# Turning four key tiles by square blocks of 32 on VectorE instead of on TensorE

### Which function is being tuned?

```python
h = rmsnorm(x, norm_g)
q, k, v, g_a, f_pre, cb, cc, ch, g_c = jnp.split(h @ w_in, SPLIT_POINTS, axis=-1)
q = rmsnorm(q.reshape(b, n, N_HEADS, HEAD_DIM), q_g)
k = rmsnorm(k.reshape(b, n, N_HEADS, HEAD_DIM), k_g)
s = jnp.einsum('bqhd,bkhd->bhqk', q, k) * ATTN_SCALE
s = jnp.where(k_pos[None, :] <= q_pos[:, None], s + decay, NEG)
p = jax.nn.softmax(s, axis=-1)
...
out = x + jnp.concatenate([rmsnorm(att, att_g) * silu(g_a),
                           rmsnorm(z, conv_g) * silu(g_c)], axis=-1) @ w_out
```

### What does the change do?

The keys of tiles 3 to 6 are turned on VectorE: at the end of a tile's turn of the loop, 16 transposes of 32 partitions by 4 x 32 elements go from `kn` to `k_side`, a buffer on chip of 128 x 4 x 128 that lies where `neg_ct` is put later. `kt_high` and `kt_low` of these tiles read `k_side` in place of bank 5. TensorE keeps the turns of tiles 0, 1, 2 and 7; waits that kept bank 5 free for the other tiles go.

```diff
+        k_side = region(spot[0])[0]("k_side", [P, CJ, P], F32)
...
+        BLOCKWISE = range(3, LAST)
...
             def kt_high(p):
...
-                bank = ps[:, 5, :].rearrange("p (j n) -> p j n", j=CJ)
+                bank = k_side[:, :, :] if p in BLOCKWISE else ps[:, 5, :].rearrange("p (j n) -> p j n", j=CJ)
...
+            def turn_blocks(p):
+
+                src = kn[:, p % 2, :].rearrange("p (j n) -> p j n", j=CJ)
+                dve.wait_ge(k_taken, 2 * p + 2)
+                dve.wait_ge(kt_low_made, p)
+                for to in range(0, P, QUAD):
+                    for at in range(0, P, QUAD):
+                        ins = dve.transpose(k_side[to:to + QUAD, :, at:at + QUAD], src[at:at + QUAD, :, to:to + QUAD])
+                ins.then_inc(k_turned, 1)
+
             def kt_low(p):
...
-                bank = ps[:, 5, :].rearrange("p (j n) -> p j n", j=CJ)
+                bank = k_side[:, :, :] if p in BLOCKWISE else ps[:, 5, :].rearrange("p (j n) -> p j n", j=CJ)
...
                 take_block(b + 2)
+                if p in BLOCKWISE:
+                    turn_blocks(p)
...
-                    pe.wait_ge(kt_low_made, p)
+                    pe.wait_ge(kt_low_made, min(p, 3))
...
-                pe.wait_ge(kt_low_made, 4)
+                pe.wait_ge(kt_low_made, 3)
...
-                pe.wait_ge(kt_low_made, 5)
...
-                pe.wait_ge(kt_low_made, 6)
...
-                if p == 5:
-                    pe.wait_ge(sample_c_taken_act, 1)
-                elif p == 6:
-                    pe.wait_ge(sample_exp_made, 2)
-                turn_k(0 if p == 2 else p - 1)
+                if p <= BLOCKWISE[0]:
+                    turn_k(0 if p == 2 else p - 1)
...
             own(17)
-            turn_k(LAST - 1)
```

### What did one profiled run look like?

One profiled execution on the slowest core, in us unless ns is written; L12 is line 12 of the kernel. 1 busy time (PEld: TensorE's weight loads), 2 busy tenths in 40 slices (PEclk: granted clock), 3 DMA queues, 4 the chain that ended last, 5 costly groups with the idle time before them and its releaser, 6 DMA issues.

```text
span 208.6 us, 3886 instructions; the slowest of 8 cores (205.8 to 208.6 us)
## 1 busy us (share of the span) xinstructions
PE 199.5 (96%) x1569; PEld 190.9 (92%) x1569; DVE 106.9 (51%) x260; ACT 92.8 (44%) x171; POOL 14.9 (7%) x34
## 2 busy tenths in 40 slices
PE   8399899899999999999999999999999999999994
PEld 8199799899999999999988999989999889889993
DVE  0382592744518443489542064212466769769542
ACT  2464642754481640343140826403648277535500
POOL 4000600000000000000000000120012000000033
PEclk9759999999999999999999999999999999999999
DMA  5999796599927255341607992139557994000003
GB/s 119 281 270 309 228 246 247 170 284 309 341 71 238 65 199 201 101 152 60 255 38 224 270 358 90 71 108 280 218 165 215 273 332 143 3 0 0 3 0 110
DMA packets 12673, 36.76 MB, mean 176 GB/s; under 512 B 1776, under 2 KB 3952, under 8 KB 12656
## 3 DMA queue, kind: packets, MB, share of 16 engines
q1 hardware_dynamic: 12656, 36.53, 55.7%
HBM read 35.15 MB, written 1.37 MB: 175 GB/s over the span
## 4 chain that ended last, share of the span: by engine, by line
PE 79%; DMA 12%; ACT 3%; DVE 2%; POOL 2%; SPq 1%; issue 1%; POOLq 0%; ACTq 0%
PE ps L1238 20%; PE ps L1197 11%; PE ps L1199 11%; PE ps L1198 11%; PE ps L1483 7%; DMA xo<-in_x_own 4%; DMA xt<-in_x_rows 4%; PE ps L1469 4%; PE ps L1458 4%; DMA xr<-in_x_tiles 3%; PE ps L1228 2%; POOL scratch L787 2%; PE ps L1438 1%; ACT xt L551 1%; PE ps L1347 1%; PE ps L1440 1%
## 5 line engine op out<-in xcount | busy, mean ns | idle before, releaser
L1197 PE MATMUL ps<-w_hi,xh 128*128 128x320 f32 (+1 forms) x192 | 64.5, 336 | 4.4 <-DVE xh L835 3.5
L1198 PE MATMUL ps<-w_lo,xh 128*128 128x320 f32 (+1 forms) x192 | 62.4, 325 | 0.0
L1199 PE MATMUL ps<-w_hi,xh 128*128 128x320 f32 (+1 forms) x192 | 62.3, 324 | 0.0
L1197 PEld LDWEIGHTS ps<-w_hi,xh 128*128 128x128 f32 x192 | 37.0, 193 | 5.7 <-DVE w_lo L840 4.7
L1198 PEld LDWEIGHTS ps<-w_lo,xh 128*128 128x128 f32 x192 | 37.0, 192 | 0.0
L1199 PEld LDWEIGHTS ps<-w_hi,xh 128*128 128x128 f32 x192 | 37.0, 192 | 0.0
L1238 PE MATMUL ps<-ho,w_raw 128*128 128x140 f32 (+1 forms) x224 | 29.0, 282 | 0.0
L1238 PEld LDWEIGHTS ps<-ho,w_raw 128*128 128x128 f32 x224 | 28.2, 189 | 0.0
L1238 PE MATMUL ps<-ho,ring 128*128 128x140 f32 (+1 forms) x160 | 20.5, 283 | 0.0
L1238 PEld LDWEIGHTS ps<-ho,ring 128*128 128x128 f32 x160 | 20.0, 189 | 0.0
L840 DVE SCALAR_TENSOR_TENSOR w_lo<-w_raw,small_f,w_hi 128x1032 fp32r<-128x1032 f32 (+2 forms) x9 | 10.6, 1174 | 15.6 <-ACT w_hi L544 15.5
(11 more groups left out here) (213 smaller groups left out, 270.8 us busy)
## 6 DMA issues: line engine op xcount, KB each, us to landing
w_raw<-in_w_blocks SPq DMA_DIRECT2D x18, 512.0 KB, 7.2
ring<-in_w_blocks SPq DMA_DIRECT2D x14, 512.0 KB, 7.8
w_raw<-in_w_kvf SPq DMA_DIRECT2D x8, 516.0 KB, 7.8
xt<-in_x_rows SPq DMA_DIRECT2D x8, 512.0 KB, 7.1
outs<-in_w_outs SPq DMA_DIRECT2D x8, 512.0 KB, 10.9
xr<-in_x_tiles SPq DMA_DIRECT2D x6, 512.0 KB, 6.5
xr<-in_x_tiles SPq DMA_DIRECT2D x2, 384.0 KB, 8.6
xo<-in_x_own SPq DMA_DIRECT2D x1, 568.0 KB, 9.1
```

The source lines that it names most:

```text
L1197: pe.matmul(out, a_hi, b_hi_, start=first, stop=False)
L1198: pe.matmul(out, a_hi, b_lo_, start=False, stop=False)
L1199: return pe.matmul(out, a_lo, b_hi_, start=False, stop=last)
```

### How long did it take before?

| what | before |
|---|---|
| time, median of 3 | 210.15 us |
| the profiled execution: time, span of its slowest core | 210.44 us, 208.6 us |
| spans of the 8 cores | 205.8 to 208.6 us |
| busy: TensorE matmul, VectorE, ScalarE, GpSimd | 199.5, 106.9, 92.8, 14.9 us |
| granted clock of TensorE, mean of a core | 0.982 to 0.992 |
| chain that ended last: TensorE, DMA, ScalarE, VectorE | 79%, 12%, 3%, 2% |

### What was predicted before the run?

The prediction took TensorE to bound the kernel where the change acts: 210.15 - 1.76 (4 x 0.44) = 208.4 us, with a little given back to later waits, so 208.5 us expected, between 207.9 and 209.7 us.

### Did it help?

The edit saved 0.81% of the run time.

The changed kernel takes 208.57 us (median of 5 runs, 208.39 to 209.19) where the kernel before takes 210.15 us (209.9 to 210.75): 1.58 us less. The ratio is 0.9919, with a 95% interval of 0.9902 to 0.9935, which is 1.37 to 2.06 us of 210.15.

What follows compares the result with a forecast made beforehand.

Steps and rivals of the forecast that it cites:

- TensorE is the bound: From the first whole chunk on, the chain runs along TensorE alone; removing four transpose groups, 0.44 us each, saves 1.76 us.
- to later waits: A little of the 1.76 us saved is given back to later waits: 208.5 us expected after 208.4.
- The waits that went with the transposes: Waits taken away with the transposes of tiles 3 to 6 were not waited at; no saving counted for them.
- VectorE's price for a transpose: 64 transposes on VectorE, estimated from small instructions of 0.24 and 0.30 us: 3.9 to 4.8 us a tile, 16 to 19 in all.
- VectorE's added work stays off the chain: VectorE, half idle, takes 16 to 19 us more work for tiles 3 to 6, and nothing reaches the chain.
- ScalarE gets the turned keys about when it used to: ScalarE gets the turned keys about when TensorE used to hand them over; the rest moves along with TensorE.
- The slack of VectorE: Tightest at tile 4: block taken 2.4 us later, about 10 us left; at 1.2 us a transpose, about 212.3 us.

### Why was the prediction right?

The main cause is TensorE's own instruction stream: it sets the end, and the 16 transposes taken out of it were 4 x 0.44 = 1.76 us of it. With the transposes put back on TensorE, where nothing reads them, and VectorE still turning the keys, the kernel took 1.0005 of its old time (0.9985 to 1.0025): the gain was gone. In the traces the same stretch of TensorE's work lasted 124.87 us before, 123.15 us after and 124.88 us with the unread transposes.

- TensorE is the bound, and what a group of transposes costs is its step in the chain that ended last. Right: 1.76 us forecast, 1.72 us in the traces, 1.58 us (1.37 to 2.06) in the measured time; 208.5 us forecast, 208.57 us measured. That the times agree within 0.1 us is in part luck: the interval is about 0.35 us wide to either side, and the little that the forecast gave back "to later waits" is no wait in the trace, where TensorE waits for no engine from 72 us on. The record of one of these transposes is 273 ns long, but they overlap, and four take 0.44 us of the stream. Whoever had added up records would have forecast 16 x 0.273 = 4.4 us. The Trainium skill (TensorE: Matmul & The Clock Gate, Part 4: PE-mode transpose) states about 275 ns for one of bf16 in a kernel's context; the record here, of float32, agrees with it at 273 ns, and the cost to the stream was two fifths of that, 0.11 us.
- The waits that went with the transposes (mainly for PSUM bank 5 to be free) cost nothing. Right: with all of them put back and the transposes still away, the ratio was 0.9911 (0.9888 to 0.9935), and the stretch 123.14 us. With the later keys this was close: at tile 4 the wait would have ended 0.2 us before TensorE came, where the kernel before had 3.3 us.
- VectorE's price for a transpose. Too low: 0.24 to 0.30 us for one, 3.9 to 4.8 us for a tile and 16 to 19 us in all were forecast from the nearest small instructions; it was 303 ns of busy time for one, 5.05 us for a tile and 20.2 us for the four, 0.316 us from one start to the next.
- VectorE's added work stays off the chain. Right: with 15 of every 16 of VectorE's transposes left out (the keys then stay unturned), VectorE was busy 107.6 instead of 125.7 us, the stretch was 123.15 us again, and the ratio was 0.9932 (0.9904 to 0.996), no faster than the change.
- ScalarE gets the turned keys about when it used to. Nearly: for tile 4 it began at 103.78 us, after 102.67 us before, having idled 3.0 us for VectorE. It then still idled 1.4 us for TensorE before its next square, so the delay was swallowed there.
- The slack of VectorE, and with it the price at which the kernel would turn slower. This step failed. The forecast took tile 4 alone: 10 us left there, room for 16 transposes at up to 0.96 us each. At that one place the 10 us were real (the block was taken at 104.92 us and its bank needed at 115.07 us). But with each tile turned twice, that is 0.63 us for each of the 16 places, far below 0.96, the kernel took 1.0144 of the time before (1.0101 to 1.0188), and TensorE stood 3.8 us at three other places: 0.8 us for the norm of the next tile's keys, 1.3 us for a copy of the sample's weights, 1.7 us for the sample's output. In that kernel VectorE's lateness went on from tile to tile: the root of the queries, behind tile 3's turn, began at 94.58 us in place of 91.52, and tile 4's turn ended only at 111.85 us. So the slack that counts is the smallest over all that VectorE hands on later, not that of the instruction right behind the new work; at the copy of the sample's weights the changed kernel had 4.3 us of it. That the time came out right in spite of this is luck as far as the slack goes: the true price, 5.05 us a tile, still fits, and 10.1 us does not. Where between the two the limit lies was not measured.

By engine, the exchange looks bad: 5.05 us of VectorE for 0.44 us of TensorE. The Trainium skill (VectorE: DVE Perf Modes, The three transpose paths and Rules for kernel authors) says that VectorE turns only blocks of 32 x 32 and that a whole 128 x 128 is for TensorE where PSUM will do as the target. The trace fits that on the blocks, with 16 instructions of 32 partitions for a tile; on the choice of engine the measurement went the other way here, because TensorE's stream set the end (78% of the chain) and VectorE had 2% of it.

### What carries over to other kernels?

Where one engine's stream is unbroken to the end, what an instruction of it is worth is its step from start to start in the chain, not its record. Moving it to an engine that is half idle can then pay even at a far higher price, as here at 11 times. Before such a move, follow everything that the receiving engine hands on later in its order, tile after tile, and take the smallest slack; a single roomy place says little. To tell a gain of work taken away from one of waits taken away, put each back alone.

### What did the runs show that was not expected?

A transpose of 32 partitions by 128 elements of float32 on VectorE is busy 303 ns, as long as the copy of 142 columns over all 128 partitions (0.30 us), though it covers a quarter of the partitions. How it would scale with partitions or columns was not run. ScalarE's cast of 128 x 512 took 620 ns from the buffer on chip and 591 ns from PSUM (medians, in the changed kernel), so reading the new buffer made that step slightly longer.
